# Output projection and LayerNorm of a decoder trunk, moved block by block into the next half's steps

**Profile.** The page is one execution under the profiler, slowest core; times in us unless marked ns, Lnnn a source line. Parts: engine busy times, 40 slices in busy tenths (PEclk is TensorE's granted clock), DMA queues, the critical chain, the costliest instruction groups (busy, mean ns, idle before and its releaser), DMA issues.

```text
span 2741.8 us, 46906 instructions; the slowest of 8 cores (2734.0 to 2741.8 us)
## 1 busy us (share of the span) xinstructions
PE 2688.7 (98%) x14680; PEld 1419.7 (52%) x14680; DVE 1815.2 (66%) x2361; ACT 1450.8 (53%) x2083; POOL 502.9 (18%) x918
## 2 busy tenths in 40 slices
PE   7999999999999999999999999999999999999997
PEld 3444456665444446666544444666654444466664
DVE  4883588834887368873588726887358862788636
ACT  4761476723766257662377625765247752467522
POOL 2221122110122112221022111221102211122110
PEclk9999999999999999999999999999999999999999
DMA  9754573444845466444484456545457444753443
GB/s 147 148 86 73 126 135 60 84 68 101 192 70 78 72 143 117 66 86 66 109 173 74 77 77 156 101 65 85 63 131 161 76 71 74 181 82 62 73 69 108
DMA packets 128986, 273.27 MB, mean 100 GB/s; under 512 B 13936, under 2 KB 19056, under 8 KB 128240
## 3 DMA queue, kind: packets, MB, share of 16 engines
q0 software_dynamic: 107296, 191.18, 45.1%
q1 hardware_dynamic: 21456, 79.10, 8.7%
HBM read 424.03 MB, written 37.32 MB: 168 GB/s over the span
## 4 chain that ended last, share of the span: by engine, by line
PE 89%; DVE 6%; issue 3%; DMA 1%; ACT 1%; DVEq 0%; POOL 0%; ACTq 0%; POOLq 0%
PE ps L261 85%; DVE XV L709 3%; DVE XV L700 2%; PE ps L268 2%; PE ps L346 2%; DMA xb<-xT 1%; ACT junk L500 0%; DVE lnS L697 0%; PE ps L280 0%; DVE XV L718 0%; ACT XT L411 0%; DVE lnS L713 0%; PE ps L270 0%; DVE XC L546 0%; DVEq L712 0%
## 5 line engine op out<-in xcount | busy, mean ns | idle before, releaser
L261 PE MATMUL ps<-xb,wring 128*128 128x384 bf16 (+1 forms) x10240 | 1931.6, 349 | 18.9 <-DMA xb<-xT 18.9
L261 PEld LDWEIGHTS ps<-xb,wring 128*128 128x128 bf16 x10240 | 1003.5, 98 | 901.5 <-issue 34.1
L732 POOL DMA_DIRECT2D wring<-wall x704 | 383.1, 547 | 1692.1 <-PE ps L261 1450.7
L474 ACT ACTIVATE XC<-ps,der 128x384 f32<-128x384 f32 (+1 forms) x160 | 98.5, 625 | 572.3 <-PE ps L261 308.8
L658 DVE SCALAR_TENSOR_TENSOR XC<-XC,ps 128x384 f32<-128x384 f32 (+1 forms) x160 | 97.3, 608 | 444.6 <-PE ps L261 444.6
L437 ACT ACTIVATE SGC<-ps,parT 128x384 f32<-128x384 f32 (+1 forms) x160 | 98.8, 623 | 325.5 <-PE ps L261 325.4
L546 DVE SCALAR_TENSOR_TENSOR XC<-XR,parT,XC 128x1024 f32<-128x1024 bf16 (+1 forms) x192 | 263.2, 1371 | 4.9 <-DVE XC L546 0.5
L261 PE MATMUL ps<-pb,wring 128*128 128x384 bf16 (+1 forms) x1280 | 259.5, 347 | 0.0
L261 PE MATMUL ps<-qb,wring 128*128 128x384 bf16 (+1 forms) x1280 | 259.5, 347 | 0.0
L346 PE MATMUL ps<-wring,mb 128*128 128x512 bf16 x1088 | 240.5, 379 | 0.0
L667 DVE SCALAR_TENSOR_TENSOR V<-V,ps 128x384 f32<-128x384 f32 (+1 forms) x160 | 97.3, 608 | 144.5 <-PE ps L261 144.5
(11 more groups left out here) (75 smaller groups left out, 2373.4 us busy)
## 6 DMA issues: line engine op xcount, KB each, us to landing
wring<-wall POOLq DMA_DIRECT2D x704, 256.0 KB, 4.7
xscr<-XV SPq DMA_DIRECT2D x51, 512.0 KB, 3.5
XV<-xscr SPq DMA_DIRECT2D x51, 512.0 KB, 5.8
XV<-xin SPq DMA_DIRECT2D x17, 512.0 KB, 4.8
y<-XV SPq DMA_DIRECT2D x17, 512.0 KB, 3.2
GB<-gb_d SPq DMA_DIRECT2D x4, 1024.0 KB, 13.8
xb<-xT POOLq DMA_DIRECT2D x3, 768.0 KB, 9.7
xb<-xT POOLq DMA_DIRECT2D x2, 1024.0 KB, 16.2
```

The source lines that it names most:

```text
L261: ins = e.matmul(ps[:, bk, 0:N], wring[:, s, k * 128:(k + 1) * 128], src[:, k, o + col:o + col + N], start=(k == 0), stop=(k == NCH - 1))
L474: e.activation(out=XC[:, col:col + N], in_=ps[:, BANK["g1", f, j, t][0], 0:N], func=AF.Tanh, bias=dv(4, l, j), scale=0.5).then_inc(S["a_s1 ...
L732: e.dma_start(out=wring[:, n % NSLOT, :], in_=wall[n // NU // 2, n % NU]).then_inc(S["d_w%d" % (n % NSLOT)], 16)
```

**Starting point.**

- time of three runs: median 3010.39 us, 2742.14 to 3160.73
- the profiled execution: 2743.34 us, its span 2741.8 us (slowest core)
- TensorE (PE) busy: 2688.7 us, 98%
- VectorE (DVE) busy: 1815.2 us, 66%
- ScalarE (ACT) busy: 1450.8 us, 53%
- DMA, mean: 100 GB/s; a weight unit lands 4.7 us after issue

**Computes.**

```
z = x @ w_in + b_in                       # 1024 -> 8 x 1024
xr, gr, cb, cc, ch, gc, g_rnn, g_conv = split(z)
xc = causal_dwconv4(xr) + b               # RG-LRU branch
r, i = sigmoid(blockdiag(xc, w_a)), sigmoid(blockdiag(xc, w_x))
a = exp(-8 r softplus(-lam));  h_t = a h_(t-1) + sqrt(1 - a^2) i xc
y_rnn  = (h * silu(gr)) @ w_rnn_out
y_conv = (cb * causal_dwconv3(cc * ch) * silu(gc)) @ w_conv_out
m = sigmoid(g_rnn) * y_rnn + sigmoid(g_conv) * y_conv
x = LayerNorm(ALPHA * x + m @ w_out)
```

**Modification.** The output blocks of half f-1 now run inside half f: block k in step k after the gates (a ninth block, of the longer halves, in merging step 0). VectorE does a block's residual after the third convolution tap; the two other passes of its norm (`centred`, `shifted`) come one step later between the taps. ScalarE does the squares before it takes the next xr, and the standard deviation and the cast behind its square root. Block b is turned two steps after its projection (LAG = 2), the last ones at the end of merging steps. The last half's blocks still run at the end. w_out has a resident tile `wo`, loaded once per layer, and the ring shrinks from 16 to 8 units. The core of the diff:

```diff
-NSLOT = 16
+NSLOT = 8
+LAG = 2
+def turned(f, k):
+    g, b = f - 1, k - LAG
+    return g >= 0 and g // 2 < DEPTH - 1 and 0 <= b < NB[g % 2]
+def projected(f, k):
+    return f > 0 and k < NB[(f - 1) % 2]
...
 # TensorE
+            def out_block(f, b):
+                bk = bank("o", f, b, 0)
+                e.wait_ge(S["v_m"], seq(f, NCH - 1, tile_of(f % 2, b)))
+                if b == 0:
+                    e.wait_ge(S["d_wo"], 16 * NCH * (f // 2 + 1))
+                for k in range(NCH):
+                    for z in range(2):
+                        ins = e.matmul(ps[:, bk + z, :], mb[:, k, b * 128:(b + 1) * 128],
+                                       wo[:, k, z * 512:(z + 1) * 512], start=(k == 0), stop=(k == NCH - 1))
+                ins.then_inc(S["p_o"], 1)
...
-                if tail:
-                    turn(f - 1, NB[1 - h] - 3)
-                    turn(f - 1, NB[1 - h] - 2)
                 for c in range(NCH):
                     for t in range(n):
                         proj("cc", f, c, t, xb)
-                    if c == 0 and tail:
-                        turn(f - 1, NB[1 - h] - 1)
+                    if turned(f, c):
+                        turn(f - 1, c - LAG)
...
                         gate("gx", 1, f, c, t)
+                    if projected(f, c):
+                        out_block(f - 1, c)
...
-                for b in range(NB[h]):
-                    ...
-                    if b >= 3 and l < DEPTH - 1:
-                        turn(f, b - 3)
+                    if projected(f, NCH + j):
+                        out_block(f - 1, NCH + j)
+                    if turned(f, NCH + j):
+                        turn(f - 1, NCH + j - LAG)
+            for b in range(NB[1]):
+                out_block(NF - 1, b)
...
 # ScalarE, in step c
+                    if projected(f, c):
+                        spread(f - 1, c)
                     if c < NCH - 1:
                         take_xr(f, c + 1)
...
+                    if projected(f, c):
+                        deviation(f - 1, c)
+                    if turned(f, c + LAG - 1):
+                        cast_block(f - 1, c - 1)
...
 # VectorE, in step c (p = c - 1)
+                    late = c > 0 and projected(f, p)
+                    if late:
+                        n_r = inverse(f - 1, p)
+                        centred(f - 1, p)
...
+                    if late:
+                        shifted(f - 1, p, n_r)
...
+                    if projected(f, c):
+                        residual(f - 1, c)
...
 # weight loads (GpSimd)
-                while nxt <= UNIT["o", f, NCH - 1] + NSLOT:
-                    load(nxt)
-                    nxt += 1
+                for j in range(NCH):
+                    while nxt <= UNIT["yc" if j else "yr", f, j] + NSLOT:
+                        load(nxt)
+                        nxt += 1
+                    if h == 0:
+                        if j:
+                            load_out(l, j - 1)
+                        if j == NCH - 1:
+                            load_out(l, j)
```

More of the change, by code:

```diff
@@ L75, in weight_units @@
             out += [(k, f, j) for k in (("g1", "g2", "yc", "yr") if j == 0 else ("g1", "g2", "yr", "yc"))]
-        out += [("o", f, k) for k in range(NCH)]
     return out
@@ L89, in pe_groups @@
         n = NT[f % 2]
-        tail = f > 0 and (f - 1) // 2 < DEPTH - 1
-        nb = NB[(f - 1) % 2]
         out += [("xr", f, 0, t) for t in range(n)]
-        if tail:
-            out += [("tr", f - 1, nb - 3, 0), ("tr", f - 1, nb - 2, 0)]
         for c in range(NCH):
             out += [("cc", f, c, t) for t in range(n)]
-            if c == 0 and tail:
-                out.append(("tr", f - 1, nb - 1, 0))
+            if turned(f, c):
+                out.append(("tr", f - 1, c - LAG, 0))
             out += [(k, f, c, t) for k in ("ch", "gc") for t in range(n)]
             out += [(k, f, c, t) for t in range(n) for k in ("ga", "gx")]
+            if projected(f, c):
+                out.append(("o", f - 1, c, 0))
             out += [("cb", f, c, t) for t in range(n)]
@@ L109, in pe_groups @@
                 out += [(k, f, j, t) for t in range(n) for k in ("g1", "g2", "yr", "yc")]
[L110 to L113, removed]
+            if projected(f, NCH + j):
+                out.append(("o", f - 1, NCH + j, 0))
+            if turned(f, NCH + j):
+                out.append(("tr", f - 1, NCH + j - LAG, 0))
+    out += [("o", NF - 1, b, 0) for b in range(NB[1])]
     return out
@@ L157 @@
     "g_zero", "g_xh", "g_uh", "g_xr", "g_u",
-    "d_par", "d_id", "d_wab", "d_st", "d_so", "d_gb",
+    "d_par", "d_id", "d_wab", "d_wo", "d_st", "d_so", "d_gb",
 ] + ["d_w%d" % i for i in range(NSLOT)] + ["d_x%d" % i for i in range(5)] + [
@@ L180, in build_nc @@
     wall = nc.dram_tensor("wall", [DEPTH, NU, 128, D], F32, kind="ExternalInput").ap()
+    wo_d = nc.dram_tensor("wo_d", [DEPTH, NCH, 128, D], F32, kind="ExternalInput").ap()
     wab_d = nc.dram_tensor("wab_d", [DEPTH, 128, 2, NCH, 128], F32, kind="ExternalInput").ap()
@@ L199, in build_nc @@
         wring = sb("wring", [128, NSLOT, D], BF16)
+        wo = sb("wo", [128, NCH, D], BF16)
         wab = sb("wab", [128, 2, NCH, 128], BF16)
@@ L411, in cast_block, with spread, deviation @@
                 e.activation(out=XT[:, n % 2, :], in_=XV[:, n % NXV, :], func=AF.Copy).then_inc(S["a_xt"], 1)
+            def spread(f, b):
+                n = blk(f, b) - 1
+                e.wait_ge(S["v_nm"], n + 1)
+                e.activation(out=junk[:], in_=XV[:, n % NXV, :], func=AF.Square, bias=lnS[:, n % 4, 1:2],
+                             accum_out=lnS[:, n % 4, 2:3]).then_inc(S["a_sq"], 1)
+            def deviation(f, b):
+                n = blk(f, b) - 1
+                e.wait_ge(S["a_sq"], n + 1)
+                e.activation(out=lnS[:, n % 4, 3:4], in_=lnS[:, n % 4, 2:3], func=AF.Sqrt, bias=epst[:, 0:1],
+                             scale=1.0 / D).then_inc(S["a_sd"], 1)
             for f in range(NF):
@@ L431, in act_prog @@
                                      bias=par(l, 3, c)).then_inc(S["a_cc"], 1)
-                    if c == 0 and tail:
-                        take_turned(f - 1, NB[1 - h] - 1)
+                    if turned(f, c):
+                        take_turned(f - 1, c - LAG)
                     for t, (col, np_, ns) in enumerate(TL[h]):
@@ L495, in act_prog @@
                             gate2(j, t)
[L497 to L509, removed]
+                    if projected(f, NCH + j):
+                        spread(f - 1, NCH + j)
+                        deviation(f - 1, NCH + j)
+                    if turned(f, NCH + j):
+                        take_turned(f - 1, NCH + j - LAG)
+                    if turned(f, NCH + j + LAG - 1):
+                        cast_block(f - 1, NCH + j - 1)
+            for b in range(NB[1]):
+                spread(NF - 1, b)
+                deviation(NF - 1, b)
         def dve_prog(e):
@@ L536, in u_tile, with residual, centred, inverse @@
                                        in1=CC[:, col:col + np_], op0=ALU.add, op1=ALU.mult).then_inc(S["v_u"], 1)
+            def residual(f, b):
+                n = blk(f, b) - 1
+                bk = BANK["o", f, b, 0][0]
+                e.wait_ge(S["d_ld%d" % (n % NXV)], 16 * (n // NXV + 1))
+                e.wait_ge(S["p_o"], n + 1)
+                e.scalar_tensor_tensor(out=XV[:, n % NXV, :], in0=XV[:, n % NXV, :], scalar=2.0 * ALPHA,
+                                       in1=ps[:, bk:bk + 2, :].rearrange("p a n -> p (a n)"), op0=ALU.mult,
+                                       op1=ALU.add, accum_out=lnS[:, n % 4, 0:1]).then_inc(S["v_v"], 1)
+                e.wait_ge(S["v_v"], n + 1)
+                e.tensor_scalar(out=lnS[:, n % 4, 1:2], in0=lnS[:, n % 4, 0:1], scalar1=-1.0 / D, scalar2=None,
+                                op0=ALU.mult).then_inc(S["v_nm"], 1)
+            def centred(f, b):
+                n = blk(f, b) - 1
+                if b == 0:
+                    e.wait_ge(S["d_gb"], 16 * (f // 2 + 1))
+                e.wait_ge(S["a_sq"], n + 1)
+                e.scalar_tensor_tensor(out=XV[:, n % NXV, :], in0=XV[:, n % NXV, :], scalar=lnS[:, n % 4, 1:2],
+                                       in1=GB[:, 0, :], op0=ALU.add, op1=ALU.mult).then_inc(S["v_t"], 1)
+            def inverse(f, b):
+                n = blk(f, b) - 1
+                e.wait_ge(S["a_sd"], n + 1)
+                return vo.tick(e.reciprocal(out=lnS[:, n % 4, 0:1], in_=lnS[:, n % 4, 3:4]))
+            def shifted(f, b, n_r):
+                n = blk(f, b) - 1
+                e.wait_ge(S["v_order"], n_r)
+                e.wait_ge(S["v_t"], n + 1)
+                e.scalar_tensor_tensor(out=XV[:, n % NXV, :], in0=XV[:, n % NXV, :], scalar=lnS[:, n % 4, 0:1],
+                                       in1=GB[:, 1, :], op0=ALU.mult, op1=ALU.add).then_inc(S["v_x"], 1)
+            def scaled(f, b):
```

(24 more changed lines are left out.)

**Forecast.** TensorE was taken to bound the kernel almost everywhere (busy 2688.7 of 2741.8 us), so only its waits could be won: 2743.3 - 17 leaves 2726 us, with 0 to 10 us to lose in new waits; range 2714 to 2752 us.

**Outcome.** Faster: a run takes 0.71% less time than it did.

The kernel after took 2723.38 us against 2743.94 us (medians of five runs each). Two of the five runs of before and one of after fell in a slower state of the chip and are left out of the comparison: without them the medians are 2723.38 and 2743.01 us. The ratio is 0.9929, with a 95% interval of 0.9909 to 0.9948: 19.6 us or 0.7% faster, 2.6 us under the forecast of 2726 us.

A forecast was written before the change was run, and what follows sets the result against it.

The forecast's parts named there:

- Nearly all 17 us at the transposes go: At half ends, TensorE's last transposes waited for ScalarE's cast; casting a step earlier should remove nearly all 17 us.
- The gain at the boundaries: At the six half boundaries: 14.8 us of transposes waiting for the cast, 17.0 with small waits, nearly all to go.
- 0 to 10 us in new waits: Allowance for TensorE waits created by the new order: 0 to 10 us lost, set against the 17 us gain.
- VectorE's slack: Between gates and next XR copy: 1.22 us slack a step; VectorE gains about 4.2, TensorE 3.5, some 0.6 should remain.
- The ring of 8 units for weights, instead of 16: Weight loads: 8 units still hold some 24 us of work, about 3.4 us each, against 4.7 us to land.
- The way to slower: Steps with a block: VectorE or ScalarE late, TensorE waits 1 us for XCB in each of 59; near 2785 us.

**Why the prediction was right, and what it missed.**

**The main cause.** TensorE is the limit, and the change took away what TensorE lost at the ends of the halves: some 33 us in waits, in matmuls at half clock and in a run of blocks that VectorE held back. It put in 13.6 us of new waits, before the output blocks in their new place. The kernel before, with only the last three transposes of each half moved behind later projections, with their casts and copies, took 2722.56 us against 2743.71, as much as the whole change gained (the changed kernel took 2723.38), with the output blocks still in a run. That these two times agree is chance: the changed kernel removed more, and with its new waits gone it took 2709.78 us. The memory side alone (ring of 8 units, w_out resident) took 2743.16 us: nothing.

**"Nearly all 17 us at the transposes go": right.** The wait there fell from 17.0 to 0.0 us, since a block is now cast a step before it is turned.

**The gain at the boundaries was forecast too small.** It was put at 17 us. To it belong the 2.5 us that the gates waited at the last boundary for XCB (the bf16 copy of the convolved channels, which the gates' matmuls read), which vanished too, and a term that was left out: after such a wait the granted clock fell to 0.50, the lower of its two levels (1.2 GHz), and the matmuls that followed ran longer, as busy time and not as idle time. In the kernel before one unit of 24 matmuls took 5.74 us instead of 4.06 at three boundaries (1.7 each), the transposes and the unit behind them lost 1.4 to 1.5 us at two, and the gates and the step behind the last boundary 1.7 us: 9.7 us together. One of the six boundaries with transposes kept its clock. This is the loss of the slowest core, whose time counts; other cores of the same execution lost less. The Trainium skill, in "TensorE: Matmul & The Clock Gate", Part 1, "What's actually happening", says that a gate halves TensorE's clock by how busy the engine has lately been; the trace agrees, with 1.00 before the wait and 0.50 behind it. The changed kernel shows 1.00 in each of these stretches.

**"0 to 10 us in new waits" was too small, and the wait sat elsewhere.** It was looked for at VectorE and ScalarE running late, with TensorE waiting for XCB. TensorE never waited for XCB. It waited for a PSUM bank: in the longer halves six gate groups go ahead of the block, the block's pair of banks starts at an even number, and where that skips a bank the pair reaches round to the bank of the first gate tile, which its tanh has not emptied yet. By the kernel's own table of banks this happens to 21 blocks, and the profile lists 21 waits, 8.9 us in all. With the block put behind the next projection instead, the kernel took 2709.78 us, so the wait cost 13.6 us: each listed 0.41 us made its step 0.57 us longer, and 11 further blocks were held up too briefly for the list.

**The two errors nearly cancelled.** 17.0 + 2.5 + 9.7 - 13.6 is 15.6 us of the measured 19.6. The rest, some 4 us, can be read from the trace of the kernel before. In its runs of blocks VectorE set a pace of about 4.17 us a block where TensorE needs about 3.9 for block and transposes; from start to start this cost 5.3 us, of which 2.2 are in the 17.0 already. And each of the seven long waits cost some 0.16 us more than listed, 1.1 us together. No run changed the pace of the blocks alone, so that part is read and not tested. The 2726 us came so close by luck: some 16 us of gain that the forecast left out met 13.6 us of waits where it allowed 0 to 10.

**VectorE's slack: right in sign, wrong in size.** VectorE waited 1.22 us in a step for XR, ScalarE's copy of the projection that it convolves next, and some 0.6 us of that were forecast to remain: 4.2 us of new work on VectorE against 3.5 us of new matmuls on TensorE. It stayed 1.22, because the new work took some 3.6 us and a wait of 0.18 us for the cb projection went. Two taps of the convolution that follow each other directly start 1.39 us apart, as the second waits for the first; with a pass of the norm between them each start comes 1.2 us after the last. So the two passes made the taps 2.1 us longer where their own durations sum to 2.6, and the residual with its small operation added 1.5.

**The ring of 8 units for weights, instead of 16: right.** TensorE waits for no weight in any trace.

**The way to slower did not open.** It was a VectorE or ScalarE that runs late and lets TensorE wait 1 us for XCB in each of the 59 steps with a block; TensorE waited for XCB in none.

**What to carry to other kernels.**

Where one engine is at 98%, list each of its waits with its place, and look at the duration of what follows the wait as well: the loss there can be over half of the wait and is booked as busy. Before a large rearrangement, try the smallest one that gives the waited-for engine something else to do first: here moving three transposes gave 21 us, and moving all the output blocks gave no more until their new wait was removed, and then 13 us on top. When work is put into a fixed rotation of buffers, look up whose buffer it takes; a wait of 0.41 us, repeated, ate 13.6 us that one projection's distance gave back.

**What the runs showed of the hardware.**

A wait of only 2.25 us on TensorE, between two groups of short transposes, was followed by a fall of the granted clock from 1.00 to 0.50. It isn't certain: at another boundary a wait of 2.70 us left the clock at 1.00. The windows of the kernel before, behind two waits of 2.7 us:

```profile
704.20:709.60 5.40, 5.39 (x25) 2.69 (x26) 4.37 (x4) 5.28 (x7) 0.19 (x1) 0.72 1.08 258
...
2063.30:2068.70 5.40, 5.39 (x37) 2.96 (x38) 4.37 (x4) 5.40 (x8) 0.19 (x1) 1.00 1.01 237
```

In the same 5.4 us the first got 25 matmuls done and the second 37. Over the eight cores of that execution, 27 of the 48 waits of 2.2 to 2.7 us at the six boundaries were followed by such a loss, of 1.3 to 1.7 us each: on core 0, the slowest, five of six, on core 6, the fastest, none, with the same waits. Their spans are 2741.8 and 2734.0 us.
